# A transformer pair on one core: the first slab of a convolution product taken one token tile at a time between two norms

**Profile.** One profiled execution on the slowest core, in us unless ns is written; L12 is line 12 of the kernel. 1 busy time (PEld: TensorE's weight loads), 2 busy tenths in 40 slices (PEclk: granted clock), 3 DMA queues, 4 the chain that ended last, 5 costly groups with the idle time before them and its releaser, 6 DMA issues.

```text
span 895.6 us, 15804 instructions
## 1 busy us (share of the span) xinstructions
PE 887.8 (99%) x6287; PEld 819.0 (91%) x6287; DVE 606.1 (68%) x811; ACT 490.3 (55%) x726; POOL 113.7 (13%) x136
## 2 busy tenths in 40 slices
PE   9999999999999999999999999999999999999997
PEld 9998988988989999888899989999999899999886
DVE  5887866866547666644466538898686788888643
ACT  7786554645646555433373347665644666666432
POOL 5551222200001000000034070001000100000000
PEclk9999999999999999999999999999999999999999
DMA  9969522343634766655547554444556386776541
GB/s 297 323 223 317 193 94 96 106 165 105 236 95 129 233 195 203 203 188 188 188 141 247 188 188 142 141 142 162 180 167 198 95 235 188 192 198 203 203 141 47
DMA packets 135764, 160.66 MB, mean 179 GB/s; under 512 B 4064, under 2 KB 113760, under 8 KB 135456
## 3 DMA queue, kind: packets, MB, share of 16 engines
q1 hardware_dynamic: 133648, 152.83, 53.2%
q0 software_dynamic: 1344, 6.03, 1.9%
q10 hardware_dynamic: 720, 1.06, 0.3%
HBM read 158.86 MB, written 1.05 MB: 179 GB/s over the span
## 4 chain that ended last, share of the span: by engine, by line
PE 96%; ACT 1%; issue 1%; DVE 1%; POOL 0%; DVEq 0%; POOLq 0%; ACTq 0%
PE tb L693 17%; PE tb L695 17%; PE tb L694 17%; PE acc L693 12%; PE acc L695 12%; PE acc L694 12%; PE acc L980 1%; PE tb L937 1%; ACT whi L1318 0%; PE tb L1171 0%; PE acc L1219 0%; PE acc L1201 0%; PE tb L1074 0%; PE tb L1056 0%; PE acc L1074 0%
## 5 line engine op out<-in xcount | busy, mean ns | idle before, releaser
L1860 DVE TENSOR_TENSOR wlo<-raw,whi 128x2048 fp32r<-128x2048 f32 x138 | 318.5, 2312 | 174.9 <-ACT whi L1318 174.5
L1318 ACT ACTIVATE whi<-raw 128x2048 fp32r<-128x2048 f32 x138 | 264.1, 1916 | 177.4 <-PE acc L695 118.3
L693 PE MATMUL tb<-xhi,whi 128*128 128x256 f32 x1192 | 331.9, 278 | 0.2
L695 PE MATMUL tb<-xhi,wlo 128*128 128x256 f32 x1192 | 329.6, 276 | 0.0
L694 PE MATMUL tb<-xlo,whi 128*128 128x256 f32 x1192 | 329.5, 276 | 0.0
L693 PEld LDWEIGHTS tb<-xhi,whi 128*128 128x128 f32 x1192 | 224.1, 188 | 1.3 <-issue 1.1
L694 PEld LDWEIGHTS tb<-xlo,whi 128*128 128x128 f32 x1192 | 224.2, 188 | 0.1
L695 PEld LDWEIGHTS tb<-xhi,wlo 128*128 128x128 f32 x1192 | 224.1, 188 | 0.0
L693 PE MATMUL acc<-whi,hid_hi 128*128 128x512 f32 x128 | 50.0, 390 | 0.0
L695 PE MATMUL acc<-whi,hid_lo 128*128 128x512 f32 x128 | 49.8, 389 | 0.0
L694 PE MATMUL acc<-wlo,hid_hi 128*128 128x512 f32 x128 | 49.8, 389 | 0.0
(11 more groups left out here) (394 smaller groups left out, 1525.2 us busy)
## 6 DMA issues: line engine op xcount, KB each, us to landing
raw<-in_w_in SPq DMA_DIRECT2D x37, 1024.0 KB, 5.2
raw<-in_w SPq DMA_DIRECT2D x32, 1024.0 KB, 5.2
raw<-in_w_up SPq DMA_DIRECT2D x44, 512.0 KB, 4.9
raw<-in_w_down SPq DMA_DIRECT2D x22, 512.0 KB, 4.1
raw<-in_w_xkv SPq DMA_DIRECT2D x8, 1024.0 KB, 5.6
raw<-in_w_out SPq DMA_DIRECT2D x8, 1024.0 KB, 5.0
raw<-in_w_mem_kv SPq DMA_DIRECT2D x4, 1024.0 KB, 5.0
raw<-in_w_xq SPq DMA_DIRECT2D x4, 1024.0 KB, 5.0
```

What stands on the lines that cost most here:

```text
L693: pe.matmul(o, a_hi, b_hi, start=start, stop=False)
L695: return pe.matmul(o, a_lo, b_hi, start=False, stop=stop)
L1318: act.activation(whi[:, n % RING, :m], raw[:, n % RING, :m], ACT.Copy).then_inc(hi_ready, 1)
L1860: dve.tensor_tensor(low(n), raw[:, n % RING, :m], whi[:, n % RING, :m].bitcast(F32), ALU.subtract).then_inc(lo_ready, 1)
```

**Old kernel.**

| what | value |
|---|---|
| time, median of 3 runs | 897.05 us (896.98 to 897.38) |
| the profiled execution's own time | 897.39 us |
| its span in the profile | 895.6 us |
| PE busy | 887.8 us, 99% |
| DVE busy | 606.1 us, 68% |
| ACT busy | 490.3 us, 55% |
| PE share of the chain that ended last | 96% |
| TensorE's idle time after 714 us | no wait in the view of waits |

**Computes.**

```python
x = x + rms_norm(mix @ w_out[l], norm_mix_post[l])

h2 = rms_norm(x, norm_ffn_pre[l])
up = causal_depthwise_conv(h2 @ w_up[l], conv_w[l], conv_b[l])   # w_up: 1024 x 5632
g, v = jnp.split(up, 2, axis=-1)
ff = (jax.nn.gelu(g, approximate=True) * v) @ w_down[l]
x = x + rms_norm(ff, norm_ffn_post[l])
```

**Patch.** The two tiles' turned parts are put in other PSUM banks, which leaves bank 0 of `tb` free. The first slab of the convolution is taken out of the loop and is computed for one token tile at a time, so each of its matmuls covers 128 tokens in place of 256. A quarter of tile 0's share (the first output, the first four of eight depths) stands between the turn of tile 0 and the turn of tile 1, behind 14 transposes of `keep_clock` in place of 24; the rest follows the turn of tile 1. The other 21 slabs make seven iterations of a loop of three.

```diff
         def h4_part(t, g):
             if t == 0:
-                bank, s = tb[:, g // 2, :], (g % 2) * T
+                bank, s = tb[:, 2 + g // 2, :], (g % 2) * T
             else:
-                bank, s = acc[:, g // 2, 0, :] if g % 2 else tb[:, 2 + g // 2, :], 0
+                bank, s = acc[:, g, 0, :] if g < 2 else tb[:, g - 1, :], 0
...
-            for t in range(TT):
-                if t:
-                    keep_clock(24, acc[:, 0, 0, 0:P])
+
+            def h4_turn(t):
+
                 pe.wait_ge(nrm["dg"], DG["h4"] + t + 1)
                 for g in range(4):
                     for k in range(2):
                         last = pe.matmul(h4_part(t, g)[:, k, :], h[:, t, (2 * g + k) * P:(2 * g + k + 1) * P], dg[:, t, :],
                                          start=True, stop=True)
                     last.then_inc(fil["t"], 1)
-            t_loop("cv", 7, "h4")
-            n = first["cv"] + 21
-            pe.wait_ge(dve_emptied, dve_evacs[n - RING])
-            t_slab(n, XHI["h4"], XLO["h4"], 0)
+
+            n0 = first["cv"]
+
+            def first_conv(c, t, pairs):
+
+                a_hi, a_lo, cut = slab(whi, n0, KT), low_slab(n0, KT), slice(t * P, t * P + P)
+                o, m = tb[:, 0, c * T + t * P:c * T + t * P + P], slice(c * P, c * P + P)
+                for g in pairs:
+                    pe.wait_ge(fil["lo"], FILL["h4"][0] + 4 * t + g + 1)
+                    for k in (2 * g, 2 * g + 1):
+                        last = mm3(o, a_hi[:, k, m], a_lo[:, k, m], XHI["h4"][:, k, cut], XLO["h4"][:, k, cut], k == 0, k == 7)
+                return last
+
+            h4_turn(0)
+            keep_clock(14, acc[:, 0, 0, 0:P])
+            split_ready(n0)
+            first_conv(0, 0, (0, 1))
+            h4_turn(1)
+            first_conv(0, 0, (2, 3))
+            first_conv(1, 0, range(4))
+            first_conv(0, 1, range(4))
+            first_conv(1, 1, range(4)).then_inc(slab_done, 1)
+            n0 += 1
+            with pe.Fori(0, 7) as i:
+                for u in range(RING):
+                    pe.wait_ge(dve_emptied, i * RING + (dve_evacs[n0 + u] - RING))
+                    t_slab(n0 + u, XHI["h4"], XLO["h4"], (u + 1) % RING, i * RING + (n0 + u + 1))
```

More of the change, by code:

```diff
@@ L1115, in _ @@
             last_row_slab("h2", chi, clo)
[L1118 to L1126, removed]
             first_slab("h2", 0)
```

**After the run.** Change in run time: +0.42%.

The changed kernel takes 900.96 us (median of 6 runs, 900.48 to 901.26) against 897.16 us before (6 runs, 896.67 to 897.38): ratio 1.0042, 95% interval 1.0032 to 1.0052. It is slower by 3.8 us. The profiled execution took 901.05 us, with a span of 899.3 us against 895.6.

The account below looks back on a forecast made before the run. TensorE was taken to bound the kernel where the change acts: 9.4 us after the second turn against 5.5 (+3.9), a later second turn +0.2, a shorter gap -0.2, together +3.9, giving 901.0 us, range 899.9 to 901.9.

Parts of the forecast that it names:

- What one matmul costs: First slab on TensorE: a matmul of 128 columns costs about 0.112 us, no cheaper than 256 columns, as weight loading sets the pace.
- The way to the other side: First slab: 128-column matmuls cost half, 84 x 0.057 = 4.8 us replaces 5.5, about 896.3 us; chance of faster 0.05.
- A later second turn: Between the turns: the 12 early matmuls wait for tile 0's second part, so the second turn starts some 0.2 us later.
- A shorter gap behind the second turn: Ahead of the slab's old first matmul: a gap of 0.28 us, waiting on nothing the trace names, may shrink, -0.2 us.
- the whole difference stay to the end: After the first slab TensorE waits for nothing, so all of the +3.9 us is kept to the kernel's end.
- the banks and the other 21 slabs change nothing: PSUM banks and remaining slabs: no change in time, as the parts are read before they are overwritten.

**Why the prediction was right.**

**Main cause.** The kernel is 3.8 us slower (900.96 us against 897.16) because the first slab's matmuls were doubled in number and not made cheaper. The slab had 48 matmuls of 256 tokens; it now has 96 of 128, and only 12 of these stand between the two turns. The 84 behind the second turn, up to the next slab, take 9.41 us where the 48 took 5.56: +3.85. With the slab put back whole, and the new banks and the new loop kept, the kernel took 897.17 us, ratio 1.0002 (0.9992 to 1.0011).

**What one matmul costs.** This step decided the case: a matmul of 128 columns was taken to cost 0.112 us, as much as one of 256, because other narrow matmuls of the kernel before were no cheaper. The slab's narrow matmuls came every 0.1117 us. The reason given, the loading of the weights, was an inference then and is borne out now: with 64 weight columns in place of 128 and the same 128 streamed tokens the interval fell to 0.0605 us and the kernel to 896.6 us; with 64 streamed tokens and all 128 weight columns it stayed 0.1117 us for as long as the clock was full. The first of these runs halves the output's partitions too; that the weight columns are what counts goes by the weight loads, which became 53 ns shorter as the interval fell by 51 ns.

**The way to the other side.** Had narrow matmuls cost half of wide ones, the time would have been about 896.3 us. The run with half the weight columns is nearly that case, and came out at 896.6 us. The arithmetic of the rival was sound; its premise was not, since to halve the tokens of a matmul leaves the weight load whole. The Trainium skill, "TensorE: Matmul & The Clock Gate", section "Back-to-back issue gap", gives about 81 ns as the sustained spacing of matmuls of 128 columns. The trace doesn't agree for these fp32r matmuls, at 112 ns, and the measurement decides.

**The small terms.** A later second turn was put at +0.2 us and measured +0.29, counted from the first turn: the early matmuls end behind the second diagonal, since they wait for the second part of tile 0. A shorter gap behind the second turn was put at -0.2 us and measured -0.40. Both had the right sign and were too small; in the sum they are -0.1 us where 0.0 was forecast, and that the misses nearly cancel is luck. For the second the prediction had no reason, as it took the gap of 0.28 us to wait on nothing that the trace names. The rows point to one: the wide slab asks for tile 1's first part, whose low half VectorE ended at 710.14, and began its first weight load at 710.25, while the split slab goes on with tile 0. The runs agree: from the start of the second turn to the first matmul behind it took 2.17 us with the slab whole and 1.78 us with all 96 narrow matmuls there. With the +3.85 us of the slab that makes +0.29 - 0.40 + 3.85 = +3.74 us from the first turn on, where +3.9 was forecast.

**What was kept.** The prediction let the whole difference stay to the end. It does: the view of waits has no wait of TensorE behind the slab in either kernel. That the banks and the other 21 slabs change nothing holds too, by the 897.17 us of the kernel with the new banks and loop and the whole slab.

**Where the good idea went.** The 12 early matmuls do save something: with all 96 behind the second turn the kernel took 902.30 us, 1.3 us more. But splitting the slab by tokens costs 48 further matmuls, 48 x 0.112 = 5.4 us, to be able to hide 12. With one of the slab's two outputs left wide, 60 matmuls stood behind the second turn and the kernel took 898.42 us: still no gain, as 60 are more than 48.

**What to carry to other kernels.**

Where each matmul loads new weights, price it by the larger of its weight load and its stream; here 128 weight columns cost 0.112 us whether 64, 128 or 256 fp32r columns are streamed, and 0.23 us with 512 (the matmuls ahead of the first turn, (702.54 - 700.27)/10 in the kernel before), so to cut the moving side from 256 to 128 doubles the cost of the work. Work that is split to fill a gap has to be counted whole: what is hidden (12 matmuls, 1.3 us) against what the split adds (48 matmuls, 5.4 us). When a part is put back for a test, put back its waits too: one wait for all parts in place of four for one each cost 1.3 us here (898.47 against 897.17) and looked like a second cause.

**What was not expected of the hardware.**

TensorE's granted clock fell from 1.00 to 0.50 (2.4 to 1.2 GHz) in the midst of back-to-back matmuls. In the run with 64 streamed tokens it had issued matmuls of 64 columns and the 16 of the second turn since 706.5 us, waiting for nothing after 708.04, when the interval went from 0.112 to 0.213 us at about 714 us; it came back at about 727.5 us, while matmuls of 256 columns ran, and the fall cost about 6.5 us. Ahead of the first early matmul the engine had waited 0.48 us. In the changed kernel the same wait of 0.48 us and the same number of matmuls at the same interval, with 128 columns each, kept the clock:

```profile
708.00:712.00 4.00, 4.00 (x38) 4.00 (x37) 3.13 (x12) 3.02 (x9) 0.15 (x1) 1.00 0.42 131
712.00:716.00 4.00, 4.00 (x39) 4.00 (x37) 3.02 (x2) 3.98 (x3) 0.00 (x0) 1.00 0.00 0
716.00:720.00 4.00, 4.00 (x38) 4.00 (x38) 1.48 (x1) 0.61 (x3) 0.00 (x0) 1.00 0.89 246
```

These are its windows, with the granted clock third from the end. So an engine that the profile shows as fully busy (5.00 of 5 us from 710 to 715) can lose its clock. It was one run with one profile, and no other width was tried.
